# Attention stage of an encoder trunk: per-head order, folded softmax, bank pairs and the swap of the keys' quarters

### What does this kernel compute?

```python
def diff_attention(h, positions, w_qkv, lq1, lk1, lq2, lk2, subln_g, w_o, lambda_init):
    q, k, v = jnp.split(h @ w_qkv, 3, axis=-1)          # 8 heads, two maps of 64 each; values 128 wide
    q = apply_rotary(q, cos, sin) * (HEAD_DIM ** -0.5)
    k = apply_rotary(k, cos, sin)                       # [x1*c - x2*s, x2*c + x1*s]
    ...
    s = jnp.einsum('bqhcd,bkhcd->bhcqk', q_blk, k)
    p = jax.nn.softmax(s, axis=-1)
    a = p[:, :, 0] - lam * p[:, :, 1]
    o = jnp.einsum('bhqk,bkhe->bqhe', a, v)
    o = rms_norm(o, subln_g) * (1.0 - lambda_init)
    return o.reshape(B, S, N_HEADS * V_DIM) @ w_o

# trunk: attention, gated conv FFN, short conv mixer, gated conv FFN, final RMSNorm
x = x + diff_attention(rms_norm(x, attn_norm_g), ...)
x = x + conv_ffn(rms_norm(x, ffn_norm_g[0]), ...)
x = x + short_conv_mixer(rms_norm(x, conv_norm_g), ...)
x = x + conv_ffn(rms_norm(x, ffn_norm_g[1]), ...)
return rms_norm(x, final_norm_g)
```

### Which lines change?

It touches the start, the attention stage, the up projections and the end:

- VectorE's two strided reductions over the eight tiles of a head's scores become three pairwise steps each, over contiguous halves, with the head's part of `A` as the scratch.
- The column maxima are turned in three transposes of 90 rows, reduced by one instruction, and spread by three transposes from a broadcast operand; the diagonal matrix and its matmul are gone.
- ScalarE's four copies that swapped the keys' quarters become four DMAs from `rot[0]` to `rot[1]`, issued by SyncE's queue.
- GpSimd does nothing before the output projection: the sine product, the low parts of the weights and the sums of squares are made by VectorE.
- `lam` is folded into the last step of the softmax, and the tail of the final norm loses an addition; half of the output is stored by ScalarE's queue.
- The steps of the heads, and the banks of values, scores, queries and output projection, are laid out anew; the up projections have three pairs of banks.
- The first three tiles of x are loaded by ScalarE's queue. The matmuls ahead of the first real one are 22 in place of 9.

```diff
-PE_WARM = 9
+PE_WARM = 22
...
-        def k_step(h, before, after):
-            return before + ["T", ("k", h, range(0, 2)), "M", ("k", h, range(2, KT)), "D"] + after
+        def k_step(h, before, turned, spread, after):
+            return (before + ["T"] + turned + ["M"] + spread
+                    + [("k", h, range(0, 6)), "D", ("k", h, range(6, KT))] + after)
 
-        V_FIRST = 3
+        V_FIRST = 4
         STEPS = [
-            k_step(2, [("v", 0, 3, range(0, 5))], [("v", 0, 3, range(5, KT))]),
-            k_step(3, [("v", 0, 4, ALL)], [("v", 0, 5, ALL)]),
-            k_step(4, [("v", 0, 6, ALL)], [("v", 0, 7, ALL)]),
-            k_step(5, [("av", 0), ("av", 1)], [("v", 1, 0, ALL)]),
...
+            k_step(2, [("v", 0, 4, range(0, 6))], [("v", 0, 4, range(6, 7))], [("v", 0, 4, range(7, KT))], []),
+            k_step(3, [("v", 0, 5, range(0, 6))], [("v", 0, 5, range(6, 7))], [("v", 0, 5, range(7, KT))], []),
+            k_step(4, [("v", 0, 6, range(0, 6))], [("v", 0, 6, range(6, 7))], [("v", 0, 6, range(7, KT))], []),
+            k_step(5, [("v", 0, 7, range(0, 6))], [("v", 0, 7, range(6, 7))], [("v", 0, 7, range(7, KT))],
+                   [("av", 0)]),
...
-        S_GROUPS = ((0, 3, 4), (3, 6, 6), (6, 8, 4))
+        S_GROUPS = ((0, 3, 4), (3, 6, 6), (6, 8, 2))
...
+            def swap_k(h):
+                sp.wait_ge(k_copied, h + 1)
+                for q in range(4):
+                    o, i = slice(32 * q, 32 * q + 32), slice(32 * (q ^ 1), 32 * (q ^ 1) + 32)
+                    sp.dma_start(rot[1][o, :], rot[0][i, :]).then_inc(k_swapped, 16)
...
             def spread_max(h):
-                pe.wait_ge(diag_made, h + 1)
-                pe.matmul(bank(7, N2), ones[:, :], diag[:, :], start=True, stop=True).then_inc(max_spread, 1)
+                pe.wait_ge(mx_made, h + 1)
+                for i in range(3):
+                    ins = pe.transpose(bank(7)[:, i * MAX_ROWS:(i + 1) * MAX_ROWS],
+                                       mx[0:MAX_ROWS, i:i + 1].to_broadcast([MAX_ROWS, P]),
+                                       ident[0:MAX_ROWS, 0:MAX_ROWS])
+                ins.then_inc(max_spread, 1)
...
-                    if p > 1:
-                        pe.wait_ge(raw_made, (l * FT + p - 1) * 2)
-                    b = 2 + 2 * (p % 2)
+                    if p > 2:
+                        pe.wait_ge(raw_made, (l * FT + p - 2) * 2)
+                    elif l == 0 and p == 0:
+                        pe.wait_ge(x_new, 6)
+                    b = 2 + 2 * (p % 3)
...
                 act.activation(rot[0][:, :], src, ACT.Copy).then_inc(k_copied, 1)
-                for q in range(4):
-                    o, i = slice(32 * q, 32 * q + 32), slice(32 * (q ^ 1), 32 * (q ^ 1) + 32)
-                    ins = act.activation(rot[1][o, :], src[i, :], ACT.Copy)
-                ins.then_inc(k_swapped, 1)
...
+            for kt in range(1, KT):
+                dve.wait_ge(sq_made, kt + 1)
+                wait(dve, sq_added, kt - 1)
+                dve.tensor_tensor(acc_all, acc_all, Xr[:, kt, :], ALU.add).then_inc(sq_added, 1)
...
             def rotate_k(h):
 
                 dve.wait_ge(k_copied, h + 1)
-                dve.tensor_tensor(rot[0][:, :], rot[0][:, :], cos_r[:, :], ALU.mult).then_inc(k_cos, 1)
                 wait(dve, s_done, 3 * (h - 1))
+                dve.tensor_tensor(Kb[h % 2][:, :], rot[0][:, :], cos_r[:, :], ALU.mult).then_inc(k_cos, 1)
+                dve.wait_ge(k_swapped, 64 * (h + 1))
+                dve.tensor_tensor(rot[1][:, :], rot[1][:, :], sin_r[:, :], ALU.mult).then_inc(k_sin, 1)
                 dve.wait_ge(k_cos, h + 1)
                 dve.wait_ge(k_sin, h + 1)
-                dve.tensor_tensor(Kb[h % 2][:, :], rot[0][:, :], rot[1][:, :], ALU.add).then_inc(k_made, 1)
+                dve.tensor_tensor(Kb[h % 2][:, :], Kb[h % 2][:, :], rot[1][:, :], ALU.add).then_inc(k_made, 1)
...
             def softmax(h):
                 s = Sc[h % 2]
-                by_column = s[:, :, :].rearrange("p t n -> p n t")
+                half = A[:, h % 4, :, :].rearrange("p t n -> p (t n)").rearrange("p (t n) -> p t n", n=N2)
+
+                def fold(row, op, k):
+
+                    dve.tensor_tensor(half[:, :, :], s[:, 0:4, :], s[:, 4:8, :], op).then_inc(folded, 1)
+                    dve.wait_ge(folded, 4 * h + 2 * k + 1)
+                    dve.tensor_tensor(half[:, 0:2, :], half[:, 0:2, :], half[:, 2:4, :], op).then_inc(folded, 1)
+                    dve.wait_ge(folded, 4 * h + 2 * k + 2)
+                    return dve.tensor_tensor(row, half[:, 0, :], half[:, 1, :], op)
 
                 dve.wait_ge(s_evac, 3 * (h + 1))
-                dve.tensor_reduce(colmax[:, :], by_column, axis=AX_X, op=ALU.max).then_inc(max_made, 1)
+                wait(dve, av_done, h - 3)
+                fold(colmax[:, 0:N2], ALU.max, 0).then_inc(max_made, 1)
                 dve.wait_ge(max_turned, h + 1)
...
-                for i, (a, b) in enumerate(((0, P), (P, 2 * P), (2 * P, N2))):
-                    ins = dve.tensor_scalar(diag[0:b - a, a:b], ident[0:b - a, 0:b - a], mx[0:b - a, i:i + 1], None,
-                                            ALU.mult)
-                ins.then_inc(diag_made, 1)
+                dve.tensor_reduce(mx[0:MAX_ROWS, :], bank(6)[0:MAX_ROWS, 0:3 * P].rearrange("p (c n) -> p c n", c=3),
+                                  axis=AX_X, op=ALU.max).then_inc(mx_made, 1)
                 dve.wait_ge(max_spread, h + 1)
                 dve.tensor_tensor(s[:, :, :], s[:, :, :], over_tiles(bank(7, N2)), ALU.subtract).then_inc(shifted, 1)
                 if 0 < h < HEADS - 1:
                     rotate_k(h + 1)
                 dve.wait_ge(exp_made, h + 1)
-                dve.tensor_reduce(expsum[:, :], by_column, axis=AX_X, op=ALU.add).then_inc(expsum_made, 1)
+                fold(expsum[:, :], ALU.add, 1).then_inc(expsum_made, 1)
+                if h + 3 < HEADS:
+                    split_wk(h + 3)
+                if h == 4:
+                    split_wv(dve, 1, 1)
...
+                if h == 3:
+                    split_wv(dve, 1, 0)
...
         def _(pool):
-            def split_wk(h):
...
-            for h in range(HEADS - 1):
-                if h:
-                    sine_k(h + 1)
-                if h + 3 < HEADS:
-                    split_wk(h + 3)
-                if h == 3:
-                    for i in range(2):
-                        split_wv(pool, 1, i)
```

More of the change, by code:

```diff
@@ L49 @@
 N2 = 2 * W
+MAX_ROWS = 90
 C_NORM = 0
@@ L233, in build @@
         q_part, q_made = sem("q_part"), sem("q_made")
-        s_done, s_evac, max_made, max_turned, mx_made, diag_made = (sem(n) for n in (
-            "s_done", "s_evac", "max_made", "max_turned", "mx_made", "diag_made"))
+        s_done, s_evac, folded, max_made, max_turned, mx_made = (sem(n) for n in (
+            "s_done", "s_evac", "folded", "max_made", "max_turned", "mx_made"))
         max_spread, shifted, exp_made, expsum_made, sum_spread = (sem(n) for n in (
@@ new lines, in build @@
+            k_step(6, [("av", 1), ("av", 2)], [("av", 3)], [("v", 1, 0, range(0, 4))], [("v", 1, 0, range(4, KT))]),
+            k_step(7, [("v", 1, 1, range(0, 6))], [("v", 1, 1, range(6, 7))], [("v", 1, 1, range(7, KT))], []),
+            [("v", 1, 2, range(0, 6)), "T", ("v", 1, 2, range(6, 7)), "M", ("v", 1, 2, range(7, KT)), ("v", 1, 3, ALL),
+             ("v", 1, 4, range(0, 5)), "D", ("v", 1, 4, range(5, KT))],
+            [("v", 1, 5, range(0, 6)), "T", ("v", 1, 5, range(6, 7)), "M", ("v", 1, 5, range(7, KT)), ("v", 1, 6, ALL),
+             ("v", 1, 7, ALL), ("ss", 0), ("ss", 1), ("av", 4), "D", ("av", 5), ("av", 6), ("ss", 2),
+             ("wo", 0, range(0, 4)), ("wo", 1, range(0, 4)), ("wo", 2, range(0, 4)), ("av", 7), ("wo", 0, range(4, 6)),
+             ("wo", 1, range(4, 6)), ("wo", 2, range(4, 6)), ("ss", 3), ("wo", 3, range(0, 6)),
+             ("wo", 4, range(0, 6)), ("wo", 5, range(0, 6))] + [("wo", m, range(6, KT)) for m in range(6)],
+        ]
@@ L287, in v_ps @@
+        O_BANK = (0, 1, 6, 7, 2, 4, 0, 1)
+        AV_BANK = (2, 4, 5, 2, 1, 0, 2, 3)
+        V_BANK = (4, 5, 2, 3, 4, 5, 4, 5, 3, 5, 4, 0, 1, 5, 0, 1)
         def v_ps(b, t):
-            return bank((4, 7)[t] if b == 0 and t < 2 else 2 + t % 2)
+            return bank(V_BANK[b * TT + t])
         def av_ps(h):
@@ L294, in dense_ps @@
         def dense_ps(s, m):
-            return bank((0, 1, 6, 7)[m % 4] if s == 0 else m % 2)[:, 0:W - 2 * s]
+            return bank(O_BANK[m] if s == 0 else (0, 1, 6, 7)[m % 4])[:, 0:W - 2 * s]
+        Q_BANK = (6, 7, 4)
         def q_ps(h):
-            return bank(4 + h // 3)[:, h % 3 * W:(h % 3 + 1) * W]
-        S_GROUPS = ((0, 3, 4), (3, 6, 6), (6, 8, 4))
+            return bank(Q_BANK[h // 3])[:, h % 3 * W:(h % 3 + 1) * W]
+        S_GROUPS = ((0, 3, 4), (3, 6, 6), (6, 8, 2))
         def scores_ps(b, n):
@@ L381, in _ @@
             for i, (h0, h1) in enumerate(Q_GROUPS[0:2]):
```

(134 more changed lines are left out.)

115 lines of the change are left out of this document (30 added, 85 removed).

### Where does the old version spend its time?

One profiled execution on the slowest core, in us unless ns is written; L12 is line 12 of the kernel. 1 busy time (PEld: TensorE's weight loads), 2 busy tenths in 40 slices (PEclk: granted clock), 3 DMA queues, 4 the chain that ended last, 5 costly groups with the idle time before them and its releaser, 6 DMA issues.

```text
span 603.3 us, 9548 instructions; the slowest of 8 cores (598.6 to 603.3 us)
## 1 busy us (share of the span) xinstructions
PE 565.1 (94%) x3936; PEld 509.4 (84%) x3936; DVE 373.6 (62%) x598; ACT 241.7 (40%) x391; POOL 116.7 (19%) x89
## 2 busy tenths in 40 slices
PE   6889979899959999899999999999999999999996
PEld 5668957678747877777999999999999999999885
DVE  3796877877887788897325555400133236578894
ACT  3857523552625251623343333200100144455482
POOL 1450330321352100100220000011100310044550
PEclk7989989899979999999999999999999999999999
DMA  7984001010401002003999999999999688844480
GB/s 193 316 257 173 1 1 36 0 36 0 173 2 36 0 1 84 21 2 108 330 335 342 338 338 334 338 312 343 340 320 348 272 273 280 284 142 140 142 278 35
DMA packets 19179, 110.17 MB, mean 183 GB/s; under 512 B 2112, under 2 KB 3776, under 8 KB 9920
## 3 DMA queue, kind: packets, MB, share of 16 engines
q1 hardware_dynamic: 19136, 109.56, 54.6%
HBM read 109.03 MB, written 0.52 MB: 182 GB/s over the span
## 4 chain that ended last, share of the span: by engine, by line
PE 54%; DVE 2%; ACT 1%; issue 0%; ACTq 0%
PE PS L653 34%; PE PS L632 9%; PE PS L589 2%; PE PS L688 2%; PE PS L689 2%; PE PS L690 2%; PE PS L483 2%; DVE expsum L1103 1%; PE PS L529 1%; DVE Sc L1099 0%; ACT Sc L816 0%; PE PS L707 0%; PE PS L502 0%; PE PS L518 0%; DVE Kb L1051 0%
## 5 line engine op out<-in xcount | busy, mean ns | idle before, releaser
L653 PE MATMUL PS<-XG,ring 128*128 128x134 f32 (+2 forms) x1792 | 204.6, 276 | 1.3 <-issue 1.1
L653 PEld LDWEIGHTS PS<-XG,ring 128*128 128x128 f32 x1792 | 203.4, 190 | 1.9 <-issue 1.9
L1162 DVE SCALAR_TENSOR_TENSOR T<-raw,par,T 128x132 f32<-128x132 f32 (+1 forms) x176 | 68.8, 438 | 10.3 <-ACT T L912 7.6
L912 ACT ACTIVATE T<-raw,par 128x132 f32<-128x132 f32 (+1 forms) x88 | 41.8, 491 | 48.2 <-DVE raw L1150 48.2
L1150 DVE TENSOR_TENSOR raw<-PS,Rm 128x134 f32<-128x134 f32 (+1 forms) x88 | 24.5, 291 | 57.8 <-PE PS L653 43.2
L632 PE MATMUL PS<-H,ring 128*128 128x132 f32 (+1 forms) x480 | 54.7, 276 | 0.5 <-DVE XO L1131 0.5
L632 PEld LDWEIGHTS PS<-H,ring 128*128 128x128 f32 x480 | 54.2, 190 | 0.8 <-issue 0.8
L483 PE MATMUL PS<-Wvh,XGh 128*128 128x512 f32 x128 | 52.8, 413 | 0.0
L429 PE MATMUL PS<-XGh,Wkh 128*128 128x512 f32 x128 | 47.2, 431 | 4.5 <-ACT Wkh L771 4.3
L1241 POOL TENSOR_TENSOR rot<-rot,table 128x1024 f32<-128x1024 f32 x8 | 22.5, 2809 | 144.9 <-ACT rot L827 128.2
L483 PE MATMUL PS<-Wvh,XGl 128*128 128x512 f32 x128 | 50.0, 390 | 0.0
(11 more groups left out here) (135 smaller groups left out, 826.3 us busy)
## 6 DMA issues: line engine op xcount, KB each, us to landing
ring<-up SPq DMA_DIRECT2D x44, 1024.0 KB, 21.1
ring<-cin SPq DMA_DIRECT2D x8, 1536.0 KB, 34.0
ring<-down SPq DMA_DIRECT2D x8, 1408.0 KB, 24.9
ring<-rows SPq DMA_DIRECT2D x22, 512.0 KB, 4.6
Wvr<-wv SPq DMA_DIRECT2D x4, 1024.0 KB, 13.2
Xr<-x SPq DMA_DIRECT2D x6, 512.0 KB, 14.0
Wkr<-wk SPq DMA_DIRECT2D x6, 512.0 KB, 3.9
ring<-wo SPq DMA_DIRECT2D x2, 1536.0 KB, 8.4
```

The lines of the kernel that those rows point to most:

```text
L653: ins = pe.matmul(bank(b)[:, 0:W - 2 * s], ring[u % SLOTS][:, c:c + P], XG[:, kt, own(s)], start=kt == 0, stop=kt == KT - 1)
L912: act.activation(T[p % 2][kind][:, 0:n - 2], raw[p % 2][kind][:, 1:n - 1], ACT.Identity, bias=ffn_col(l, p, kind, 3), scale=ffn_col(l, p, ...
L1162: dve.scalar_tensor_tensor(out=t, in0=raw[p % 2][kind][:, off:off + n - 2], scalar=ffn_col(l, p, kind, c), in1=t, op0=ALU.mult, op1=ALU.ad ...
```

### How long did it take before?

| what | value |
|---|---|
| time, median of 3 runs | 604.39 us (602.82 to 605.21) |
| the profiled execution's span | 603.3 us (slowest of 8 cores, 598.6 to 603.3 us) |
| PE busy | 565.1 us (94%) |
| DVE, ACT, POOL busy | 373.6, 241.7, 116.7 us |
| 10 to 15 us: granted clock of TensorE | 0.55 |
| 35 to 40 us: granted clock | 0.66 |
| 80 to 85 us: granted clock | 0.73 |
| 170 to 175 us: PE busy | 0.00 us |
| 175 to 180 us: granted clock | 0.50 |
| 330 to 400 us: PE busy, share of the DMA engines | 69.75 us, 1.00 |
| 595 to 600, 600 to 604 us: PE busy | 2.90, 0.00 us |

### What did the forecast say?

TensorE, busy 565 of 603 us, was taken to set the end, so only its idle time and low clock could be won. 6.1 + 2.5 + 5 + 1 + 2 + 1 + 0.7 - 4 = 14.3 us less: 590 us, 582 to 599.

### Faster or slower?

Faster: a run takes 6.7% less time than it did.

| | before | changed |
|---|---|---|
| time, median | 604.72 us (602.82 to 605.21) | 564.17 us (563.82 to 564.32) |
| ratio | | 0.9333, 95% interval 0.9318 to 0.9349 |
| span of the profiled execution | 603.3 us | 562.4 us |
| PE busy | 565.1 us | 552.1 us |
| span less PE busy | 38.2 us | 10.3 us |

The kernel became 40.5 us faster.

A forecast was written before the change was run, and what follows sets the result against it.

The forecast's parts named there:

- the other waits on VectorE: Attention stage: TensorE's waits for maxima and sums, 7.4 us, and 2.3 more for the diagonal; 5 of 9.7 us counted.
- the longest gap: Attention stage: TensorE's 6.1 us wait for the diagonal matrix beside GpSimd's split of the values' weights, expected to go.
- 2.5 + 1 us for the clock: Attention stage: 2.5 us for clock 0.50 in the 5 us behind the 6.1 us gap, 1 us with the other waits.
- ahead of TensorE: Attention stage: VectorE, about 3.5 us shorter a head against some 1.2 + 1.2 us added, was to keep ahead.
- some 3 us: Attention stage: VectorE's time for the split of the values' weights, which took GpSimd 9.04 us beside the diagonal's products.
- 1 + 2 for the clock less 4 for the squares on VectorE: Start: 1 us gained otherwise, 2 us by the longer warm-up's clock, 4 us lost to VectorE's added squares.
- The charge of 4 us: Start: loss from VectorE's squares ahead of the rotary tables, mostly covered by one more tile of values before the scores.
- The longer warm-up: Start: more warm-up products should hold the clock where it was 0.55, worth 2 us.
- the 7 us charged: Start: seven added tiles of squares on VectorE, about 7 us more ahead of the rotary tables.
- Three pairs of banks: Up projections: could bring little, as TensorE was nearly without a gap at full clock from 330 us to the tail.
- The tail: End of the kernel: expected 0.7 us shorter.
- the strongest way to slower: DMA swaps and added VectorE work come late: scores wait 2 us a head, tables 7; 609 us; slower by over 0.5%: 0.08.

### Why was the prediction wrong?

The forecast was 590 us, 582 to 599, faster with a chance of 0.84. The kernel went that way, and almost three times as far: 564.2 us from 604.7, or 40.5 us against 14.3 forecast.

**The main cause.** TensorE no longer waits for VectorE in the attention stage. That stage lost 29.3 us, of 208.5, like for like: its 18.1 us of idle time became 0.1, and the granted clock rose from 0.97 in the mean to 1.00. Two parts of the change bring this, VectorE's own steps (folds in place of strided reductions, and no GpSimd beside them) and the new layout. Two kernels divide the whole: with the changed kernel's order, banks, start and end, but VectorE's strided reductions, GpSimd's part and ScalarE's swaps as before, the time was 582.3 us (22.4 us less than before); with the old order and the old start and end, but the folds, the new spreading of the maximum and GpSimd's work moved to VectorE, 586.2 us (18.6 less). So over the whole kernel the two add up, 41.0 us for 40.5 measured. In the attention stage alone the first took 193.4 us, 198.9 with the tile of values that had moved out, so 9.6 of the 29.3 us; the second took 191.9 us, so 16.6; the 3.1 us that remain come only with both. Both kernels have the new spreading, so it is counted in both figures, and what it is worth by itself stays open.

**Within VectorE's work neither half pays much in the new order without the other.** With only the strided reductions put back the changed kernel took 580.6 us, with only GpSimd's part put back 581.5, with both and the swaps 582.3, and with neither 564.2. A fold is 1.27 + 0.72 + 0.44 = 2.43 us (2.3 was forecast), against 4.0 for a strided reduction, but only while GpSimd is still: beside its split of weights, a fold step of 0.72 us took 4.92 us. The reduction is slow but wasn't slowed: 3.94 us beside GpSimd. The three steps in the changed kernel (busy us, mean ns):

```profile
L1141 DVE TENSOR_TENSOR A<-Sc 128x1072 f32<-128x1072 f32 x16 | 20.3, 1272 | 7.4 <-ACT Sc L867 4.1 <-ACT Sc L861 2.9
L1143 DVE TENSOR_TENSOR A<-A 128x536 f32<-128x536 f32 x16 | 11.5, 717 | 0.5
L1145 DVE TENSOR_TENSOR colmax<-A 128x268 f32<-128x268 f32 x8 | 3.5, 438 | 0.3
```

In the old order it was otherwise: there the folds with the new spreading alone took 14.7 us off (589.9 us), and moving GpSimd's work 3.8 us more.

**The step that failed: the other waits on VectorE.** The prediction took the waits listed for maxima, sums and diagonal, 9.7 us without the longest gap, expected half of them back, and added 2.5 + 1 us for the clock. So it had 14.6 us for the attention stage, where 29.3 came. Two things made it too small. First, the list holds only time in which TensorE stood: 18.1 us were idle in the stage, and 11.2 us more were in the busy time, at low clock and in products that nothing followed at once, where the sum had 3.5 us for the clock. Second, nearly the whole sum came back, not half: the changed kernel is busy for 173.61 of 173.70 us. The prediction had VectorE "ahead of TensorE", which was right in the end (140.0 us busy of 173.7, and no wait of TensorE), but halved the waits all the same; that premise gives back all of them.

**The longest gap, 6.1 us and the clock behind it.** The cause was right: three small products of VectorE took 8.14 us beside GpSimd's split of the values' weights, where they took 0.61 us without it. (The same work put on VectorE takes more than the "some 3 us" of the prediction: in the changed kernel the two splits alone take 4.6 us there.) But the removal of the diagonal doesn't remove the gap. With folds and new spreading on the kernel before, a gap stayed, 5.8 us long, in front of the maxima; it left when GpSimd's work left.

**The start, -9.0 us measured, against a net loss of 1 us forecast** (1 + 2 for the clock less 4 for the squares on VectorE). The charge of 4 us was wrong in sign. By the trace GpSimd's additions of squares were themselves the load: beside them VectorE's low parts of x, 0.75 us each in the changed kernel, took 14.24 us for six. In the kernel before (start, busy us):

```profile
23.23 13.59 POOL L1235 TENSOR_TENSOR Xr<-Xr 128x1024 f32<-128x1024 f32 x5 [11.68 <-ACT Xr L760]
23.80 14.24 DVE L982 SCALAR_TENSOR_TENSOR XGl<-Xr,par,XGh 128x512 fp32r<-128x512 f32 x6 [0.76 <-ACT XGh L768]
```

TensorE's waits for them fell from 3.9 to 0.5 us and the wait of 2.9 us for the queries vanished; one of 1.8 us for a high part of x is new. VectorE had made one of the seven additions before, so it took on six and not seven, at 1.22 us each, 7.3 us: near the 7 us charged, but TensorE never waited for them. The longer warm-up did its part: the first projection began at 8.2 instead of 9.3 us, and the clock in 10 to 15 us was 1.00 instead of 0.55, though 0.82 and 0.84 in the 10 us behind. How the 9.0 us divide between these and the second queue was not isolated.

**The rest.** Three pairs of banks with the projections around them were forecast at nothing; from the first up projection to the first row product the time fell by 3.3 us. This comes with the layout and not with VectorE's work: the stretch took 257.0 to 257.1 us in every kernel with three pairs and 260.3 to 260.4 in every kernel with two. Which part of the layout it is, no run divides. The tail was forecast 0.7 us shorter; from the end of the last row product to the end of the kernel it took 5.2 us in place of 5.4, while the row products grew by 1.6 us, of which 1.4 are a new wait of TensorE for GpSimd's low rows. The swap by DMA, named as the strongest way to slower, cost nothing and gave nothing: with ScalarE's copies back the kernel took 563.2 us.

### What carries over to other kernels?

Before summing waits, cut the busy engine's time into stages and set its busy time against what its instructions need at full clock; with short waits the loss inside "busy" can be more than half of the idle time. When a small VectorE operation is several times as long as its like elsewhere, look for GpSimd in the same microseconds: moving its work to VectorE can pay although VectorE becomes fuller. Speeding up one of two loads that lie over each other may show little until the second goes too (here 1.7 and 0.8 us of 18.1), so test them together before either is dismissed.

### What did the runs show of the hardware?

- Operations of VectorE with two inputs in SBUF that met an operation of GpSimd ended only 0.3 to 1.1 us after it had ended, about their own length: 4.92 instead of 0.72 us, 4.61 instead of 0.44, 5.49 instead of 1.34. A strided reduction, with one input, took its usual time beside GpSimd (3.94 us). The small products for the diagonal were slowed as well: their `tensor_scalar` form has one tensor input, and took 4.06 us for three beside GpSimd and 0.61 without.
- A maximum over the middle of three axes by three contiguous steps took 2.43 us where one strided reduction of the same 2144 elements a partition took 4.0.
- After gaps of 6.1 and 9.2 us TensorE's products ran at clock 0.50, that is at 1.2 GHz, in the next 5 us.
- A DMA of 128 KB from SBUF to SBUF landed 2.3 us after its issue (median of 32). The four of a swap are issued one after another over 2.4 us, and where an idle engine waited for all four, it started 4.2 us after the first issue: no sooner than ScalarE's four copies, 4.1 us.
